# State-space loop: the copy of the state goes behind the second step's exponentials, and a square root goes ahead of a square

### What does this kernel compute?

```python
cb = einsum('bclgn,bcsgn->bgcls', cc, bc)                    # scores C.B in a chunk
L = exp(where(tril, a_cs[l] - a_cs[s], -inf))                # decays
y_diag = einsum('bgrcls,bcsgrp->bclgrp', cb[:, :, None] * L, x)
states = einsum('bclgn,bgrcl,bclgrp->bcgrpn', bc, decay, x)  # state after a chunk
y_off = einsum('bclgn,bcgrpn,bgrcl->bclgrp', cc, prev, exp(a_cs))
y = (y_diag + y_off + d_skip * xs) * silu(z)
y = y * rsqrt(mean(y * y over the group's 256) + eps) * norm_g
return y @ w_out
```

### Which lines change?

Three things in ScalarE's loop. The copy of group g's state is issued in the group's second step, behind that step's exponentials, where it was in the first step, behind the first step's exponentials. Its wait for the reader of the buffer asks for the same value of the semaphore as before (n - 3 at the odd step is n - 2 at the even one). The square root of the first eight sums is issued in the last step, ahead of the square of step 12, where it came after that square. The other engines' programs are unchanged.

```diff
             for n in range(2 * G):
                 g, t = n // 2, n % 2
                 if n >= 2:
                     decays(n)
-                if t == 0:
+                if t:
                     act.wait_ge(S.g_st, g + 1)
                     if g >= 2:
-                        act.wait_ge(S.g_y, n - 2)
+                        act.wait_ge(S.g_y, n - 3)
                     A(stT[:, g % 2, :], PS[:, 6, 0:256], ACT.Copy).then_inc(S.g_stready, 1)
+                if n == 2 * G - 1:
+                    act.wait_ge(S.ys_ms, 1)
+                    A(ysstd[:, 0:G], ysms[:, 0:G], ACT.Sqrt).then_inc(S.ys_std, 1)
                 if n >= 3:
                     gated_square(n - 3)
-            act.wait_ge(S.ys_ms, 1)
-            A(ysstd[:, 0:G], ysms[:, 0:G], ACT.Sqrt).then_inc(S.ys_std, 1)
             split(2 * FIRST["ssm_out"] + 3)
```

### Where does the old version spend its time?

One profiled execution on the slowest core, in us unless ns is written; L12 is line 12 of the kernel. 1 busy time (PEld: TensorE's weight loads), 2 busy tenths in 40 slices (PEclk: granted clock), 3 DMA queues, 4 the chain that ended last, 5 costly groups with the idle time before them and its releaser, 6 DMA issues.

```text
span 1622.6 us, 26203 instructions
## 1 busy us (share of the span) xinstructions
PE 1566.4 (97%) x10342; PEld 1365.8 (84%) x10342; DVE 1130.8 (70%) x1417; ACT 841.1 (52%) x1279; POOL 98.9 (6%) x142
## 2 busy tenths in 40 slices
PE   7989999899999999998899999999999998999999
PEld 7878799788888888887788888888889987788887
DVE  4878855576667776657676767767678846676675
ACT  7554555544446444464654436444467657554443
POOL 0067000000000000000000000000000034000000
PEclk9999999999999999999999999999999999999999
DMA  7310353345453555544355554555535540345452
GB/s 292 114 70 4 130 194 131 117 170 210 172 200 137 200 186 202 179 166 149 106 180 181 192 195 159 205 181 186 202 130 182 182 174 34 132 171 196 177 204 105
DMA packets 37219, 263.60 MB, mean 162 GB/s; under 512 B 4368, under 2 KB 4496, under 8 KB 5904
## 3 DMA queue, kind: packets, MB, share of 16 engines
q1 hardware_dynamic: 36432, 259.80, 45.3%
q0 software_dynamic: 704, 2.62, 0.5%
HBM read 261.36 MB, written 1.05 MB: 162 GB/s over the span
## 4 chain that ended last, share of the span: by engine, by line
PE 88%; DVE 7%; ACT 4%; issue 1%; DMA 0%; SPq 0%; DVEq 0%; ACTq 0%
PE PS L558 21%; PE PS L488 14%; PE PS L490 13%; PE PS L489 13%; PE PS L559 11%; PE PS L562 3%; PE PS L561 2%; PE PS L795 1%; DVE w_lo L1796 1%; PE PS L782 1%; PE PS L456 1%; PE PS L572 1%; ACT w_hi L1234 1%; PE PS L573 1%; ACT x_normed L1726 1%
## 5 line engine op out<-in xcount | busy, mean ns | idle before, releaser
L1796 DVE TENSOR_TENSOR w_lo<-raw_weights,w_hi 128x1024 fp32r<-128x1024 f32 x488 | 590.2, 1226 | 352.8 <-ACT w_hi L1234 351.9
L1234 ACT ACTIVATE w_hi<-raw_weights 128x1024 fp32r<-128x1024 f32 x488 | 505.9, 1054 | 296.0 <-PE PS L490 144.1
L558 PE MATMUL PS<-h_both,w_hi 128*128 128x512 f32 x1470 | 527.5, 398 | 0.0
L559 PE MATMUL PS<-h_both,w_lo 128*128 128x256 f32 x1470 | 412.5, 281 | 0.0
L558 PEld LDWEIGHTS PS<-h_both,w_hi 128*128 128x128 f32 x1470 | 276.6, 188 | 59.0
L559 PEld LDWEIGHTS PS<-h_both,w_lo 128*128 128x128 f32 x1470 | 277.7, 189 | 8.7
L488 PE MATMUL PS<-w_hi,g_hi 128*128 128x512 f32 x440 | 171.5, 390 | 0.0
L490 PE MATMUL PS<-w_hi,g_lo 128*128 128x512 f32 x440 | 171.2, 389 | 0.0
L489 PE MATMUL PS<-w_lo,g_hi 128*128 128x512 f32 x440 | 171.2, 389 | 0.0
L488 PE MATMUL PS<-h_both,w_hi 128*128 128x256 f32 x560 | 161.3, 288 | 5.8 <-DVE w_lo L1796 3.9
L489 PE MATMUL PS<-h_both,w_hi 128*128 128x256 f32 x560 | 159.2, 284 | 0.0
(11 more groups left out here) (416 smaller groups left out, 1947.4 us busy)
## 6 DMA issues: line engine op xcount, KB each, us to landing
raw_weights<-W SPq DMA_DIRECT2D x244, 1024.0 KB, 4.8
post_gain<-post_gains POOLq DMA_DIRECT2D x3, 512.0 KB, 4.0
x_resid<-x SPq DMA_DIRECT2D x2, 512.0 KB, 4.3
arena<-mem POOLq DMA_DIRECT2D x1, 1024.0 KB, 7.1
out<-x_resid SPq DMA_DIRECT2D x2, 512.0 KB, 2.6
ptab<-cols SPq DMA_DIRECT2D x1, 817.0 KB, 9.1
ctab<-consts SPq DMA_DIRECT2D x1, 758.0 KB, 5.8
rtab<-rows SPq DMA_DIRECT2D x1, 176.0 KB, 13.0
```

The source lines that it names most:

```text
L558: mm(both_out, hi, h_both[:, :, c, :], start=c == 0, stop=False)
L559: mm(PS[:, bank + j, 0:T], lo, h_hi[:, c, :], start=False, stop=False)
L1234: A(w_hi[:, n % H, :], raw[:, n % (2 * R), :], ACT.Copy).then_inc(S.hi_ready, 1)
L1796: v.tensor_tensor(w_lo[:, n % H, :], raw[:, n % (2 * R), :], w_hi[:, n % H, :].bitcast(F32), ALU.subtract).then_inc(S.lo_ready, 1)
```

### How fast was the old version?

| what | value |
|---|---|
| median of three runs | 1626.26 us |
| profiled execution, its own time | 1624.4 us |
| its span in the profile | 1622.6 us |
| TensorE matmul busy | 1566.4 us (97%) |
| VectorE busy | 1130.8 us (70%) |
| ScalarE busy | 841.1 us (52%) |
| granted TensorE clock, share of full | 0.994 |
| the 8 copies of the state | from 1344.1 to 1377.8 us, 0.384 us each |
| ScalarE idle ahead of them, for the state's product | 11.6 us, 7 times |
| table load ahead of the first root | 1.283 us, once |
| the first root itself | 0.209 us, once |

### What was expected?

No engine was full; a chain going round every 4.98 us per group of heads set the pace. Savings of 3.0 us in the loop and 1.5 us in the last group made 4.5 us: 1621.7 us, range 1620.0 to 1623.9.

### What happened to the run time?

About level: a run takes 0.34% less time than it did.

The changed kernel takes 1619.63 us (median of 6 runs, 1618.22 to 1621.93) against 1626.16 us for the kernel before (6 runs, 1624.77 to 1626.33), so the medians differ by 6.5 us. The ratio on record for these runs is 0.9966, with a 95% interval of 0.9956 to 0.9977: it stands for 5.5 us less, between 3.7 and 7.2 us. By either figure the kernel is faster, by 0.34% to 0.40%, and by somewhat more than the 4.5 us forecast; the median lies 0.4 us under the low end of the forecast range.

What follows compares the result with a forecast made beforehand.

Steps and rivals of the forecast that it cites:

- The main cause: State-space loop, ScalarE: state's copy idles 1.73 us, so second-step exponentials start 1.15 us after their scores.
- A second chain takes over: State-space loop: first-step exponentials to next scores limit the period to near 4.4 us; 0.6 us per group, 3.0 us.
- The last group: Loop's end: exponentials' interval shrinks some 1.4 us, root drops 0.4 us square, gains 0.3 us copy; 1.5 us.
- Nothing gives it back: Output projection, after the reciprocal: nothing behind it was found to take the saved time back.
- The other side: Loop, TensorE: late copy holds the old-state product 0.4 us in each of seven groups, nothing gained; 1629 us; slower: 0.03.

Runs made afterwards that it cites:

- the filler: One more multiplication of 96 columns on GpSimd ahead of the gate in first steps from group 2, against the changed kernel: 1623.57 us (one run).

### Why was the prediction right, and where its size was off?

**The main cause.** In the kernel before, ScalarE did the state's copy ahead of the second step's exponentials, and sat 1.73 us in front of the copy in each full group of the loop until TensorE had made the state, although the scores for those exponentials had been ready for 1.15 us when they began. With the copy behind them they start 0.04 us after their scores. A group then takes 4.20 us where it took 4.98 us, and the last group's second exponentials come 1.55 us sooner still. With the copy alone moved, the kernel took 1619.25 us against 1625.51 us, and a group 4.20 us too. With the root alone moved, a group took 4.97 us. The forecast named this wait, and it was the cause.

**A second chain takes over: right in kind, short in size.** The forecast held that the 1.15 us would not be had in full, because the first step's exponentials, VectorE's two multiplications, TensorE's products and the next scores form a loop of their own, and set its period near 4.4 us: five intervals of 0.6 us, 3.0 us. Measured were 3.82 us over the six intervals, nearly all in the last five (0.76 us each; the first gave 0.02 us, and the forecast had left it out). The mis-sized term is this period. It was read off the kernel before, where VectorE's multiplication of tokens by decays takes 0.68 us, since it runs into GpSimd's gate. In the changed kernel it takes 0.43 us: the gate starts earlier against it, and is all but over; 4.44 us less these 0.25 us is 4.19 us. Moved 0.3 us later by a small multiplication in front of it, the gate stretched VectorE's instruction to 0.76 us, and a group took 4.52 us. The forecast also said that VectorE's sums would fill most of its wait of 1.03 us for the second exponentials. They do: in the changed kernel that wait is gone, and VectorE takes up those decays at 1357.01, behind its sums and 0.28 us after the exponentials are done.

**What holds 4.20 us.** Not that chain alone. Half the first step's exponentials left out gave 4.21 us, half the gate left out gave 4.18 us, and both together 4.02 us. Two loops of nearly the same length run side by side. One is the forecast's. The other goes from GpSimd's gate of the second step to its next multiplication, to its gate of the next first step, to VectorE's multiplication held up behind it, through VectorE's product of decays and scores and its sums, and back to the gate: 1352.97 to 1357.17, 4.20 us. This second loop was not in the forecast; a term for GpSimd was missing. With both cut, TensorE has no idle time left, and its own 4.02 us is the next limit.

**The last group: right.** Forecast were 1.4 us for the interval between the last two sets of exponentials, and 0.1 us from the root leaving a square of 0.4 us behind while the copy of 0.3 us joins ahead of it. Measured were 1.55 and 0.12 us. The first of the two can be more than the 1.15 us for which scores had lain ready, since the second step's scores come sooner too: 1.97 us after the first exponentials, against 2.43 us before. With the copy moved and the root not, the stretch to the reciprocal was 0.41 us longer, so the root's place alone is worth one square (0.41 us), of which the copy that now comes ahead of the root takes 0.29 us back (3.37 against 3.08 us).

**Nothing gives it back: right.** From the reciprocal to the output projection's first product it takes 4.52 us before and 4.53 us after. That product starts 6.2 us earlier, and the span ends 6.2 us earlier.

**The other side** was that the copy, now late, would hold TensorE's product with the old state. It did so once, for 0.3 us, in the last step. Elsewhere the copy is done (1357.01) before TensorE has finished the next group's scores (1357.74), behind which that product stands.

**The sum.** Forecast were 4.5 us; the traces give 3.82 + 1.55 + 0.12 = 5.5 us. The two profiled spans differ by 6.2 us, 0.7 us more, which was there before the loop began. The interval of the runs, 3.7 to 7.2 us, holds the forecast, the traces' 5.5 us and the medians' 6.5 us. So of the 2 us between the forecast and the medians, 0.8 us is the period that was put too long and 0.2 us the last group. The other 1 us can't be told from the spread of the executions.

### What carries over to other kernels?

In a loop over several engines, look on each in-order engine for an instruction that waits for a late input while the one behind it has its inputs already: compare the start of that one with the end of what it needs. The difference is a first measure of what a swap can bring in one iteration (here 1.15 us), and not a bound: 0.78 us came in a full group, and 1.55 us in the last. How much comes is set by the next loop of waits, so write down every loop that closes over one iteration, the one over the least busy engine too, with its sum. Durations read where two engines overlap are not constants: a reorder shifts the overlap and with it the duration.

### What did the runs show of the hardware?

VectorE's multiplication of two SBUF tensors (256 columns) takes 0.43 us free of GpSimd. When it starts while GpSimd's gate is under way it ends 0.28 or 0.29 us after the gate's end, whenever it started: before 1356.92 against 1356.63, with the filler 1359.51 against 1359.23, with half the exponentials 1360.91 against 1360.63. The gate itself is no longer for it (0.72 to 0.74 us). The other way round, GpSimd's multiplication behind it ends 0.47 or 0.48 us after VectorE's end, whenever it started: in the changed kernel 1355.71 against 1355.24, before 1357.40 against 1356.92. In the changed kernel it shows 0.79 us there, and 0.61 us in the group's other step (1354.92 and 1353.66). VectorE's multiplication with a PSUM operand takes 0.68 us with GpSimd at work (1355.16) or without (1346.76). The Trainium skill states a rule for this under "SBUF — State Buffer", section "SBUF: two separate sides": VectorE's operations with two SBUF inputs, against a GpSimd operation that reads SBUF, and GpSimd's operations take turns on a port pair; whoever starts first holds it for the whole instruction, and the other is blocked. The trace agrees, by those ends; and in the changed kernel the blocked end and the free end fall on the same 1355.24.

The switch of ScalarE's table for the root costs little besides the load of 1.28 us: the load starts 0.02 us after the copy's end (1373.80 to 1373.82) and the root 0.01 us after the load. Without a switch, the square behind a copy starts 0.14 us before the copy's end (1356.87 against 1357.01), so the whole switch is some 1.45 us by an estimate from these rows. The Trainium skill, "ScalarE: Activation LUTs", section "What ACT_TABLE_LOAD costs", gives 1283 ns for the load, with which the trace agrees, and about 1380 ns of drain for each switch, which this trace doesn't show; here the measurement decides.
